# Sliding-window attention: two key heads on the two halves of the array's rows, values and ones in one stationary block

**Profile.** The page is one execution under the profiler, slowest core; times in us unless marked ns, Lnnn a source line. Parts: engine busy times, 40 slices in busy tenths (PEclk is TensorE's granted clock), DMA queues, the critical chain, the costliest instruction groups (busy, mean ns, idle before and its releaser), DMA issues.

```text
span 3830.7 us, 65966 instructions; the slowest of 8 cores (3808.9 to 3830.7 us)
## 1 busy us (share of the span) xinstructions
PE 3691.8 (96%) x21770; PEld 2015.9 (53%) x21770; DVE 2026.9 (53%) x3407; ACT 2178.5 (57%) x3588; POOL 444.0 (12%) x1099
## 2 busy tenths in 40 slices
PE   5679899999999999999999999999999999999999
PEld 2334454646556464554646556464554646455456
DVE  5456636454555545455454555545455455555534
ACT  6768565473645737366473746747465572746622
POOL 0100102011010111101011010101101011010100
PEclk9999999999999999999999999999999999999999
DMA  8887975746556474654746556474655746465464
GB/s 246 263 280 241 290 250 171 237 150 220 179 185 225 149 245 143 230 186 164 241 151 220 176 191 217 159 255 137 221 181 180 244 149 219 163 214 204 137 209 149
DMA packets 214314, 772.87 MB, mean 202 GB/s; under 512 B 23776, under 2 KB 24032, under 8 KB 213984
## 3 DMA queue, kind: packets, MB, share of 16 engines
q1 hardware_dynamic: 213408, 767.65, 60.5%
q10 hardware_dynamic: 576, 1.01, 0.1%
HBM read 670.00 MB, written 98.57 MB: 201 GB/s over the span
## 4 chain that ended last, share of the span: by engine, by line
PE 89%; DMA 5%; ACT 2%; issue 2%; DVE 1%; SPq 0%; POOL 0%; DVEq 0%; ACTq 0%; POOLq 0%
PE bank L656 89%; DMA wF<-wscr 2%; DMA wA<-wscr 1%; ACT fa L612 1%; DMA stg<-wall 0%; DMA act<-wall 0%; SPq L672 0%; ACT L612 0%; DMA x1scr<-xt 0%; PE bank L664 0%; ACT ef L612 0%; ACT wA L612 0%; ACT wF L612 0%; DVE wA L624 0%; DVE fa L634 0%
## 5 line engine op out<-in xcount | busy, mean ns | idle before, releaser
L656 PE MATMUL bank<-h2T,wF 128*128 128x512 bf16 x5632 | 1294.8, 380 | 11.1 <-DVE wF L624 3.4
L656 PE MATMUL bank<-hT,wA 128*128 128x512 bf16 x4224 | 985.0, 383 | 47.2 <-DMA wA<-wscr 23.7
L656 PEld LDWEIGHTS bank<-h2T,wF 128*128 128x128 bf16 x5632 | 546.0, 98 | 664.2 <-issue 30.9
L656 PEld LDWEIGHTS bank<-hT,wA 128*128 128x128 bf16 x4224 | 412.0, 99 | 519.9 <-issue 72.2
L629 DVE SCALAR_TENSOR_TENSOR ef<-bank,cft,ef 128x512 f32<-128x512 f32 x704 | 520.0, 747 | 284.7 <-ACT ef L612 243.3
L656 PE MATMUL bank<-wF,act 128*128 128x256 bf16 x5632 | 656.8, 273 | 10.2 <-DMA wF<-wscr 10.1
L656 PEld LDWEIGHTS bank<-wF,act 128*128 128x128 bf16 x5632 | 545.7, 98 | 104.5 <-issue 13.5
L612 ACT ACTIVATE ef<-bank,cft 128x512 f32<-128x512 f32 x352 | 273.3, 781 | 311.8 <-PE bank L656 301.1
L634 DVE TENSOR_TENSOR act<-ef,bank 128x512 bf16<-128x512 f32 x352 | 241.7, 687 | 386.2 <-PE bank L656 382.0
L612 ACT ACT_TABLE_LOAD x304 | 390.0, 1283 | 18.2 <-DVE og L624 7.0
L612 ACT ACTIVATE ef<-ef 128x512 f32<-128x512 f32 x352 | 210.0, 624 | 188.4 <-DVE ef L629 187.5
(11 more groups left out here) (94 smaller groups left out, 3608.6 us busy)
## 6 DMA issues: line engine op xcount, KB each, us to landing
wF<-wscr SPq DMA_DIRECT2D x450, 512.0 KB, 4.5
wA<-wscr SPq DMA_DIRECT2D x405, 512.0 KB, 4.6
xt<-x SPq DMA_DIRECT2D x128, 512.0 KB, 6.4
x1scr<-xt SPq DMA_DIRECT2D x64, 512.0 KB, 4.7
xt<-x1scr SPq DMA_DIRECT2D x64, 512.0 KB, 8.4
x<-x1scr SPq DMA_DIRECT2D x64, 512.0 KB, 6.9
y<-x SPq DMA_DIRECT2D x64, 512.0 KB, 5.5
stg<-wall SPq DMA_DIRECT2D x60, 512.0 KB, 10.4
```

The lines of the kernel that those rows point to most:

```text
L656: inst = h.matmul(res(out), lhsT=res(lhsT), rhs=res(rhs), start=st, stop=sp_)
```

**Starting point.**

| | us |
|---|---|
| median of 3 runs (lowest to highest) | 3837.66 (3831.29 to 3838.88) |
| the profiled execution's own time | 3832.27 |
| its span on the slowest core | 3830.7 |
| spans of the 8 cores | 3808.9 to 3830.7 |
| TensorE matmuls busy | 3691.8 (96%) |
| ScalarE busy | 2178.5 (57%) |
| VectorE busy | 2026.9 (53%) |
| chain that ended last: PE / DMA / ACT | 89% / 5% / 2% |

**Task.**

```python
scores = einsum('bnikgd,bnjkd->bkgnij', q, k2) * (ATT_HD ** -0.5)   # k2: previous + current block
scores = where(valid, scores - slopes * delta, -inf)
m = maximum(max(scores, -1), sink)
e = exp(scores - m)
probs = e / (sum(e, -1) + exp(sink - m))
out = einsum('bkgnij,bnjkd->bnikgd', probs, v2)
```

**Patch.** The key block keeps both heads, 64 rows each, with no zeros. A score matmul contracts over the 64 rows of its head; two of them, on rows 0 to 63 and 64 to 127, are issued one after the other into two banks. The stationary block of the values has ones, not zeros, in the columns of the other head, so that one matmul gives the values' product on one half of the output's partitions and the denominator on the other; each head has its own bank. The four matmuls with ones go. The denominators' logarithm is taken in eight calls on 64 partitions, which read one half and write the other, where it was four on 128; the last multiply is two on 64 partitions, where it was one; the write of the keys is one on 128 partitions, where it was two on 64. The limit of banks for stage A is 6, was 5, and `hold` is 6000, was 4000.

```diff
-CAPS = dict(pA=5, pF=5)
-TUNE = dict(rF=1, skew=4, gc=0, foff=0.2, hold=4000.0)
+CAPS = dict(pA=6, pF=5)
+TUNE = dict(rF=1, skew=4, gc=0, foff=0.2, hold=6000.0)
...
-            P.record("pool", lambda h, i_=i_: h.memset(knz[i_][:], 0.0), [], bknz, 700.0)
-            P.record("pool", lambda h, i_=i_: h.memset(vtz[i_][:], 0.0), [], bvtz, 700.0)
+            P.record("pool", lambda h, i_=i_: h.memset(vtz[i_][:], 1.0), [], bvtz, 700.0)
...
-            for kv in range(2):
-                ps_ = slice(kv * 64, (kv + 1) * 64)
-                STT(knz[kv][ps_, 1:NB + 1, :], bk[ps_, :]..., kg[ps_, 0:1], ln[ps_, :]..., ALU.mult, ALU.mult, [bk, ln] + C("cf"), bknz[1:])
+            STT(kn[:, 1:NB + 1, :], bk.lz()..., kg[:, 0:1], ln.lz()..., ALU.mult, ALU.mult, [bk, ln] + C("cf"), bkn[1:])
...
-                for kv in range(2):
-                    for kb in kbs:
-                        bkC = bank(pPA)
-                        PE([(bkC..., knz[kv][:, b + kb, :], qn[:, :, sl], True, True, T)], [bknz[b + kb]] + col(bqn, b), [bkC])
+                hs = [slice(0, 64), slice(64, 128)]
+                for kb in kbs:
+                    bks = [bank(pPA) for kv in range(2)]
+                    PE([(bks[kv]..., kn[hs[kv], b + kb, :], qn[hs[kv], :, sl], True, True, T // 2) for kv in range(2)],
+                       [bkn[b + kb]] + col(bqn, b), bks)
+                    for kv in range(2):
...
-                bkP = bank(pPA)
-                bkD = bank(pPA)
-                PE([(bkP.lz(), vtz[kv][:, b + kb, :], eps[(kv, kb)].lz(), ...) for i_, (kv, kb) in enumerate(prs)] +
-                   [(bkD.lz(), onesz[:, kv, :], eps[(kv, kb)].lz(), ...) for i_, (kv, kb) in enumerate(prs)],
-                   [bvtz[b + kb] for kb in kbs] + list(eps.values()) + C("cbb"), [bkP, bkD])
+                bkv_ = [bank(pPA) for kv in range(2)]
+                PE([(bkv_[kv].lz(), vtz[kv][:, b + kb, :], eps[(kv, kb)].lz(), ...) for kv in range(2) for i_, kb in enumerate(kbs)],
+                   [bvtz[b + kb] for kb in kbs] + list(eps.values()), bkv_)
                 rd = vb(pFA, "rd")
-                for g in range(4):
-                    A(rd[:, gsl], bkD[:, gsl], AF.Ln, [bkD, bsink], [rd], n=128, bias=sinkexp[:, g:g + 1], ...)
+                for kv in range(2):
+                    for g in range(4):
+                        A(rd[hs[kv], gsl], bkv_[kv][hs[1 - kv], gsl], AF.Ln, [bkv_[kv], bsink], [rd], n=128, bias=sinkexp[hs[1 - kv], g:g + 1], ...)
                 A(rd.lz(), rd.lz(), AF.Exp, [rd], [rd], scale=-1.0, tset=SET_E)
-                TT("dve", qn[:, :, sl], bkP..., rd..., ALU.mult, [bkP, rd], col(bqn, b), psum=True)
+                for kv in range(2):
+                    TT("dve", qn[hs[kv], :, sl], bkv_[kv][hs[kv], :]..., rd[hs[kv], :]..., ALU.mult, [bkv_[kv], rd], col(bqn, b), psum=True)
```

More of the change, by code:

```diff
@@ L418, in _host_consts @@
     c["blk64"] = blk.astype(bf)
[L419 to L422, removed]
     sm = np.ones((128, T), dtype=np.float32)
@@ L500 @@
 CFN = 248
-CB = dict(ident=(0, 128), blk64=(128, 128), ones=(256, 128), onesz=(384, 256), scan=(640, 512))
-CBN = 1152
+CB = dict(ident=(0, 128), blk64=(128, 128), ones=(256, 128), scan=(384, 512))
+CBN = 896
 def build_program(seq=SEQ):
@@ L546, in build_program @@
         ident, blk64, ones_bf, scanmask = cbv("ident"), cbv("blk64"), cbv("ones"), cbv("scan")
-        onesz = cbv("onesz").rearrange("p (a n) -> p a n", a=2)
         g1, g2, og_r, qg_r, kg, sinkraw, gqrow, gkrow, cb = (cfv(n_) for n_ in ("g1", "g2", "og", "qg", "kg", "sink", "gqrow", "gkrow", "cb"))
@@ L573, in build_program @@
         qn = sb("qn", [128, 4, T], BF16)
-        knz = [sb(f"knz{i}", [128, NB + 1, 128], BF16) for i in range(2)]
+        kn = sb("kn", [128, NB + 1, 128], BF16)
         vtz = [sb(f"vtz{i}", [128, NB + 1, 128], BF16) for i in range(2)]
@@ L722, in build_program @@
         bS32 = mk("S32")
-        bknz = [mk(f"kn{b}") for b in range(NB + 1)]
+        bkn = [mk(f"kn{b}") for b in range(NB + 1)]
         bvtz = [mk(f"vt{b}") for b in range(NB + 1)]
@@ L838, in stage_a @@
             if ti > 0:
+                CP("pool", kn[:, 0, :], kn[:, NB, :], [bkn[NB]], [bkn[0]], n=128)
                 for kv in range(2):
-                    CP("pool", knz[kv][:, 0, :], knz[kv][:, NB, :], [bknz[NB]], [bknz[0]], n=128)
-                    CP("pool", vtz[kv][:, 0, :], vtz[kv][:, NB, :], [bvtz[NB]], [bvtz[0]], n=128)
+                    vs = slice(kv * 64, (kv + 1) * 64)
+                    CP("pool", vtz[kv][:, 0, vs], vtz[kv][:, NB, vs], [bvtz[NB]], [bvtz[0]], n=128)
                 CP("dve", ddif[par][:, :, 0:1], ddif[1 - par][:, :, NB:NB + 1], [bdd[1 - par]], [bdd[par]], n=4)
@@ L899, in stage_a @@
             ln = qknorm(bk)
-            for kv in range(2):
-                ps_ = slice(kv * 64, (kv + 1) * 64)
-                STT(knz[kv][ps_, 1:NB + 1, :], bk[ps_, :].rearrange("p (b t) -> p b t", t=128), kg[ps_, 0:1],
-                    ln[ps_, :].rearrange("p (b t) -> p b t", t=128), ALU.mult, ALU.mult, [bk, ln] + C("cf"), bknz[1:])
+            STT(kn[:, 1:NB + 1, :], bk.lz().rearrange("p (b t) -> p b t", t=128), kg[:, 0:1],
+                ln.lz().rearrange("p (b t) -> p b t", t=128), ALU.mult, ALU.mult, [bk, ln] + C("cf"), bkn[1:])
             bk = bank(pPA)
@@ L966, in swa_block @@
                 eps = {}
-                for kv in range(2):
-                    for kb in kbs:
-                        bkC = bank(pPA)
-                        PE([(bkC.lz().rearrange("p (g t) -> p g t", t=128), knz[kv][:, b + kb, :], qn[:, :, sl], True, True, T)], [bknz[b + kb]] + col(bqn, b), [bkC])
+                hs = [slice(0, 64), slice(64, 128)]
+                for kb in kbs:
+                    bks = [bank(pPA) for kv in range(2)]
+                    PE([(bks[kv].lz().rearrange("p (g t) -> p g t", t=128), kn[hs[kv], b + kb, :], qn[hs[kv], :, sl], True, True, T // 2) for kv in range(2)],
+                       [bkn[b + kb]] + col(bqn, b), bks)
+                    for kv in range(2):
@@ L971, in swa_block @@
                         ef = VBuf(pFA, "ef", 2)
-                        TT("dve", ef.lz(), bkC.lz(), dm[:, kv, kb, :], ALU.add, [bkC] + C("dm"), [ef], psum=True)
+                        TT("dve", ef.lz(), bks[kv].lz(), dm[:, kv, kb, :], ALU.add, [bks[kv]] + C("dm"), [ef], psum=True)
                         ep = eps[(kv, kb)] = VBuf(pBA, "ep", 1)
                         A(ep.lz(), ef.lz(), AF.Exp, [ef, bneg], [ep], bias=negshift[:, 0:1], nap=1, tset=SET_E, chain="ep")
-                prs = [(kv, kb) for kv in range(2) for kb in kbs]
@@ L976, in swa_block @@
-                bkP = bank(pPA)
-                bkD = bank(pPA)
-                PE([(bkP.lz(), vtz[kv][:, b + kb, :], eps[(kv, kb)].lz(), i_ == 0, i_ == len(prs) - 1, T) for i_, (kv, kb) in enumerate(prs)] +
-                   [(bkD.lz(), onesz[:, kv, :], eps[(kv, kb)].lz(), i_ == 0, i_ == len(prs) - 1, T) for i_, (kv, kb) in enumerate(prs)],
-                   [bvtz[b + kb] for kb in kbs] + list(eps.values()) + C("cbb"), [bkP, bkD])
+                bkv_ = [bank(pPA) for kv in range(2)]
+                PE([(bkv_[kv].lz(), vtz[kv][:, b + kb, :], eps[(kv, kb)].lz(), i_ == 0, i_ == len(kbs) - 1, T) for kv in range(2) for i_, kb in enumerate(kbs)],
+                   [bvtz[b + kb] for kb in kbs] + list(eps.values()), bkv_)
@@ L981, in swa_block @@
                 rd = vb(pFA, "rd")
-                for g in range(4):
-                    gsl = slice(g * 128, (g + 1) * 128)
-                    A(rd[:, gsl], bkD[:, gsl], AF.Ln, [bkD, bsink], [rd], n=128, bias=sinkexp[:, g:g + 1], nap=1, psum=True, tset=SET_E)
+                for kv in range(2):
+                    for g in range(4):
+                        gsl = slice(g * 128, (g + 1) * 128)
+                        A(rd[hs[kv], gsl], bkv_[kv][hs[1 - kv], gsl], AF.Ln, [bkv_[kv], bsink], [rd], n=128, bias=sinkexp[hs[1 - kv], g:g + 1], nap=1, psum=True, tset=SET_E)
@@ L985, in swa_block @@
                 A(rd.lz(), rd.lz(), AF.Exp, [rd], [rd], scale=-1.0, tset=SET_E)
-                TT("dve", qn[:, :, sl], bkP.lz().rearrange("p (g t) -> p g t", t=128), rd.lz().rearrange("p (g t) -> p g t", t=128), ALU.mult,
-                   [bkP, rd], col(bqn, b), psum=True)
+                for kv in range(2):
+                    TT("dve", qn[hs[kv], :, sl], bkv_[kv][hs[kv], :].rearrange("p (g t) -> p g t", t=128), rd[hs[kv], :].rearrange("p (g t) -> p g t", t=128), ALU.mult,
+                       [bkv_[kv], rd], col(bqn, b), psum=True)
@@ L1130, in _in_maps @@
     put("kg", np.tile(f("k_norm_g")[0], 2).reshape(128, 1))
-    put("sink", np.repeat(f("attn_sinks")[0].reshape(2, 4), 64, axis=0))
+    put("sink", np.repeat(f("attn_sinks")[0].reshape(2, 4)[::-1], 64, axis=0))
     put("gqrow", np.broadcast_to(f("q_norm_g")[0], (128, 64)))
@@ L1136, in _in_maps @@
     shared["cf"] = cf
```

(2 more changed lines are left out.)

**Estimate beforehand.** The prediction took TensorE, busy 998.5 of 1000 us in the steady part, to bound the kernel: 3837.7 - 82 (55 for the ones, 27 for pair overlap) + 8 for waits = 3764 us, in 8 of 10 cases between 3743 and 3793.

**Outcome.** Change in run time: -0.26%.

| | before | after |
|---|---|---|
| median, us | 3837.72 | 3827.46 |
| ratio after / before (95% interval) | | 0.9974 (0.9962 to 0.9986) |
| span of the profiled execution, slowest core, us | 3830.7 | 3822.6 |
| the same, mean of the 8 cores, us | 3821.7 | 3815.3 |

Executions in which a die ran at a lower granted clock are left out of all ratios here; where too few were left, no interval is given. The change is faster by 0.26%, about 10 us, where 74 us had been forecast.

A forecast was written before the change was run, and what follows sets the result against it.

The forecast's parts named there:

- A matmul taken away should shorten the span by its slot: TensorE in the steady part: removing the 254 matmuls with ones, at 0.216 us each, was to save 55 us.
- The pair overlaps: Attention's score matmuls on TensorE: two on different array rows run together, saving 27 us if fully; taken as likelier, 3 to 1.
- Both engines have room: ScalarE and VectorE, near 55% busy, take some 94 us of logarithms and second multiplies; 8 us allowed for waits, breaks, order.
- the sixth bank starving the MLP: Longer attention chain and stage A's sixth bank cost the MLP 1.5 us at each of 64 blocks, near 3850 us; slower: 0.06.

**Why the prediction was wrong.**

**The main cause.** The change replaced work on TensorE by more calls on ScalarE and VectorE, and in the order of before these calls cost about what the removed matmuls gave. With 254 of the matmuls left out and the order of all engines kept, the kernel took 0.9902 of the time before (37 us less). With the same matmuls left out, the same order, and the logarithm split in eight calls and the multiply in two, it took 1.001: the split costs some 41 us. The score pairs on half the rows add 10 us, by the mean span when they were put back to 128 rows. As mean spans of the cores, from one execution each and each step on top of the one ahead of it: 3821.7 - 37.3 (matmuls) + 42.4 (calls) - 1.8 (new order, limits and a bank per head together, the difference of two runs) - 9.7 (pairs) = 3815.3. So the kernel got faster, as forecast, only by what was left of 47 us gained and some 41 lost.

**"A matmul taken away should shorten the span by its slot", 55 us: right in kind, too large.** With the order kept, 37 us came. A steady tile (512 rows, in the middle of the span; 228.5 us before) gave 2.5 of 3.45 us, since a wait for ScalarE of about 1 us came up in each; and the stretch up to the MLP's first matmul of the second product, some 433 us in which TensorE was idle for about 100 already, gave 3.

**"The pair overlaps", 27 us: the overlap is there, its gain mostly isn't.** The second matmul of a pair starts 3 ns after the first, but there are breaks of about 100 ns on both sides; a lone pair gains 13 ns, two in a row 229. In all the halves are worth 9 to 10 us.

**"Both engines have room", 8 us for all waits: this step failed.** It read a busy share near 55% in the steady part, and counted 94 us of new calls as if they could go anywhere. In the order of before they cost 42 us in two places. Some 23 are ahead of the MLP's first second-product matmul (432.8 to 456.1 us). The rest is mostly 1.2 us in each steady tile, in waits of TensorE for ScalarE's and VectorE's results; in the changed kernel TensorE waited 25.3 us for ScalarE's work on the MLP's `ef`, where it had waited 2.7.

At the start ScalarE has little room: 21.5 of 25 us busy from 100 to 125 us before the change, 22.4 after it. There the changed kernel had the attention's calls between the conversions of weights, and the loads that wait for them paused, with the DMA engines at 0.31 where they were at 0.83. With only the conversions of stage A's weights moved ahead, the same calls and the same order from the third tile on, the first such matmul came at 431.2 in place of 454.9 us, and the kernel took 0.9901 of the time before. So the loss at the start hangs on the order of calls and conversions, not on the sum of ScalarE's work, which hardly grew: 2178.5 to 2204.0 us, as its loads of function tables took 94 us less. What stays open is how much of that loss is the calls' and how much the new order's: the kernel before with the new limits alone paused in the same way (0.30) and reached this matmul 11 us late. Nor were the conversions put first in the kernel before.

**The other side as it was told, the sixth bank starving the MLP: not what happened.** With five banks and the old hold the changed kernel took 1.0175 of the time before. On the old structure the new limits hurt (1.012).

**What to carry to other kernels.**

A busy share of the steady part, or of the whole span, says nothing of the stretch in which an engine paces the loads: before adding calls to an engine, look at its share where the kernel warms up (86% here, where 55% was read), and at what stands behind it in the queue. A call on half the partitions costs as much as on all (362 and 369 ns here), so splitting a result over two banks doubled the calls behind it; count them as you count the matmuls. Where a program orders the work ahead of time, test a change with the order held fixed, since the order alone moved this kernel by 1 to 2%; and then test the order too, since a held order wasn't planned for the added calls.

**What the hardware showed unexpectedly.**

Two matmuls over 64 rows each started 3 ns apart, so the halves really run at once, but a switch between full and half rows cost about 100 ns each way: 634 ns from neighbour to neighbour for a lone pair, where full slots take 647. "TensorE: Matmul & The Clock Gate", The mechanism, in the Trainium skill draws packed tiles as starting about 4 ns apart; the 3 ns agree.

Where the loads paused, the granted clock was lower too: from 100 to 125 us it was 0.70 of full in the changed kernel, 1.00 before, and 0.88 with the conversions first, on the slowest core of each. TensorE was busy there for 17.3, 19.2 and 18.9 of 25 us. Whether the pause caused it wasn't tested.
